# Five sums over chunks that end token half by token half, a shorter reciprocal root, and a norm folded into the next one's weights

### What does this kernel compute?

```python
h = h + merged @ w_out                                   # stage "out"
h = h + peer(rmsnorm(h, norm2_w), ...)                   # stages "pu", "pv"
x = rmsnorm(h, final_norm_w)                             # the first layer's last norm
x = x + 0.5 * rms_norm(swiglu(rms_norm(x, ffn1_pre_g), ffn1_w_gu, ffn1_w_down), ffn1_post_g)   # "gu1", "dn1"
x = x + rms_norm(mixer(rms_norm(x, mix_pre_g)), mix_post_g)                                     # "in2", "wo"
x = x + 0.5 * rms_norm(swiglu(rms_norm(x, ffn2_pre_g), ffn2_w_gu, ffn2_w_down), ffn2_post_g)   # "gu2", "dn2"

def rms_norm(x, g): return x * lax.rsqrt(jnp.mean(x * x, axis=-1, keepdims=True) + 1e-6) * g
```

### What does the change do?

The last two chunks of each of the five sums are taken together (`acc_tail`), in the order token half 0, first and second 512 features of token half 1. Squares, root and residual follow in the same pieces. The root has two Newton-like steps with other constants in place of three. The norm after "pv" is not applied ahead of the transposes: its weights go into the next norm's column weights, and both roots are computed together afterwards (`two_roots`). `turned` puts the transposes in other banks, and `split_unit` puts the product that spreads the root row into the middle of the second unit. The part of the weight stream that was made beside a sum's last chunk is made after the next norm. The last store is cut in three.

```diff
-            for k in range(4):
+            for k in range(2):                      # TensorE, "out"
                 pe.wait_ge(bt_done, k + 1)
-                acc_chunk(CH["out"] + k, CH["out"] + k, xh, xl, 2 * k, k == 0, k == 3)
+                acc_chunk(CH["out"] + k, CH["out"] + k, xh, xl, 2 * k, k == 0, False)
+            pe.wait_ge(bt_done, 4)
+            acc_tail(CH["out"] + 2, CH["out"] + 2, [(xh[:, 4:6], xl[:, 4:6]), (xh[:, 6:8], xl[:, 6:8])])
...
+            def acc_tail(c, cmod, halves, beside=None):
+                pe.wait_ge(w_low, c + 2)
+                def part(tt, nb):
+                    tok = slice(tt * P, tt * P + P)
+                    for j, (sh, sl) in enumerate(halves):
+                        slot = (cmod + j) % RING
+                        for k in range(2):
+                            o = (2 * k + nb) * 512
+                            ins = three(acc[:, 2 * tt + nb, :], (sh[:, k, tok], sl[:, k, tok]),
+                                        (wh[:, slot, o:o + 512], wl[:, slot, o:o + 512]),
+                                        False, j == 1 and k == 1)
+                    return ins
+                part(0, 0)
+                part(0, 1).then_inc(a_half, 1)
+                part(1, 0).then_inc(a_half, 1)
+                if beside is not None:
+                    beside()
+                part(1, 1).then_inc(c_done, 2)
...
+            def split_unit(c, u):
+                pe.wait_ge(w_low, c + 1)
+                pe.wait_ge(u_free, u + 1)
+                unit_tile(c % RING, u % 2, 0)
+                scale_row()
+                unit_tile(c % RING, u % 2, 1).then_inc(c_done, 1)
...
-            for j in range(4):
-                value_step(15, j, last=j == 3)
+            for j in range(2):                      # TensorE, "pv"
+                value_step(15, j)
+            pe.wait_ge(a_l, 64)
+            acc_tail(CV + 62, CV + 62, [(ah[:, j, :, :], al[:, j, :, :]) for j in range(2)],
+                     beside=lambda: turn_resid("pv", UN["gu1"], tts=(0,)))
...
             def add_norm(stage, scratch, factor=1.0):     # VectorE
-                v.wait_ge(c_done, CH[stage] + dict(_sizes)[stage])
-                weighted(scratch)
-                if factor != 1.0:
-                    link(v.tensor_scalar(rstd[:, :], rstd[:, :], factor, None, ALU.mult))
-                for tt in range(TT):
-                    next_resid(v.scalar_tensor_tensor(resid[:, tt, :], scratch[:, tt, :], rstd[:, tt:tt + 1],
-                                                      resid[:, tt, :], ALU.mult, ALU.add))
+                weights()
+                squares(1)
+                link(v.tensor_tensor(scratch[:, 0, :], acc_of(0), wb[:, :], ALU.mult))
+                mean(0, 1, factor=factor)
+                root(0, 1)
+                next_resid(...resid[:, 0, :]...)
+                for n in range(2):
+                    squares(1)
+                    ins = v.tensor_tensor(scratch[:, 1, half(n)], acc[:, 2 + n, :], wb[:, half(n)], ALU.mult)
+                ins.then_inc(wb_used, 1)
+                both_halves()
+                mean(1, 2, factor=factor)
+                root(1, 2)
+                for n in range(2):
+                    next_resid(...resid[:, 1, half(n)]...)
...
+            def two_roots():
+                v.wait_ge(r_ok, nr[0])
+                weigh(1)
+                v.engine_nop().then_inc(wb_used, 1)
+                squares(4)
+                k = ROOT ** 2
+                link(v.tensor_scalar(var[:, 0:2], ssq[:, 0:2], k / D, k * EPS, ALU.mult, ALU.add))
+                link(v.scalar_tensor_tensor(var[:, 2:4], var[:, 0:2], EPS, ssq[:, 2:4], ALU.mult, ALU.add))
+                root(0, 4)
+                spread_root(2)
...
-            def ffn(gu, dn, nf, w):
+            def ffn(gu, dn, nf, w, stage):                # VectorE
+                if stage == "pv":
+                    first_norm()
                 normed(w, UN[gu])
-                diagonal()
+                if stage == "pv":
+                    two_roots()
+                else:
+                    diagonal()
                 C, U = CH[gu], UN[gu]
+                ahead(C - 1)
...
-                for c in range(CH[dn], CH[dn] + 11):
+                for c in range(CH[dn], CH[dn] + 10):
                     ahead(c)
```

More of the change, by code:

```diff
@@ L64 @@
     _n0 += _n
-LAST_R = 2 * 5
+TAILS = ("out", "pv", "dn1", "wo", "dn2")
+R_OF = {"out": 0, "pv": 3, "dn1": 8, "wo": 11, "dn2": 14}
+HALF = D // 2
+ROOT = 1024.0 / 27.0
 GT = 8
@@ L118, in build_program @@
         gT = sb("gT", [P, 3, T], BF16)
[L119 to L125, removed]
+        ssq = sb("ssq", [P, 4])
+        var = sb("var", [P, 4])
+        nw_i = sb("nw_i", [P, 4], I32)
+        nw_a = sb("nw_a", [P, 4])
+        nw_b = sb("nw_b", [P, 4])
+        rstd = sb("rstd", [P, 4])
+        fcol = sb("fcol", [P, KD])
+        sb("shift_y", [P, 36])
         st = ExitStack()
@@ L255, in turned, with in_bank @@
         def turned(k, u):
-            return (acc[:, k, 0:T] if k < 4 else mb[:, k - 4, 0:T] if k < 6 else
-                    ub[:, 1 - u % 2, (k - 6) * T:(k - 5) * T])
+            bank = (mb[:, 0, :], mb[:, 1, :], ub[:, 1 - u % 2, :], acc[:, 0, :], acc[:, 1, :])
+            at = k % 2 * T if k >= 2 else 0
+            return bank[k if k < 2 else k // 2 + 1][:, at:at + T]
+        def in_bank(k):
+            return k + 1 if k < 2 else (k | 1) + 1
         raw_in = [sem(f"raw_in{k}") for k in range(RAW)]
@@ L284, in build_program @@
         sq_ok = sem("sq_ok")
-        half_ok = sem("half_ok")
+        a_half = sem("a_half")
+        t_ok = sem("t_ok")
         consts = sem("consts")
@@ L373, in _ @@
                 load(c, c % RAW)
-            for tt in range(TT):
-                sp.wait_ge(r_ok, LAST_R + tt + 1)
-                sp.dma_start(out[tt * P:tt * P + P, :], resid[:, tt, :]).then_inc(x_out, 16)
-            sp.wait_ge(x_out, 32)
+            for n, (tt, lo, hi) in enumerate(((0, 0, D), (1, 0, HALF), (1, HALF, D))):
+                sp.wait_ge(r_ok, R_OF["dn2"] + n + 1)
+                sp.dma_start(out[tt * P:tt * P + P, lo:hi], resid[:, tt, lo:hi]).then_inc(x_out, 16)
+            sp.wait_ge(x_out, 48)
         @block.gpsimd
@@ L405, in _ @@
             pool.dma_start(bgate[:, :], A["b_gate"]).then_inc(par1, 16)
+            pool.dma_start(fcol[:, :], A["fcol"]).then_inc(par1, 16)
             pool.dma_start(rb[:, :, :], A["rel"]).then_inc(rb_in, 16)
@@ L559, in read_acc, with square, square_resid, square_acc @@
                 last.then_inc(c_read, 1)
-            nsq, nr, nn = [0], [0], [0]
-            halves = [0]
-            def square(src, scratch, tt):
+            nsq, nn = [0], [0]
+            def square(src, scratch, col, scale=1.0):
                 if nsq[0]:
                     act.wait_ge(sq_ok, nsq[0])
-                act.activation(scratch[:, :], src, ACT.Square, accum_out=ssq[:, tt:tt + 1]).then_inc(sq_ok, 1)
+                act.activation(scratch[:, 0:src.shape[1]], src, ACT.Square, scale=scale,
+                               accum_out=ssq[:, col:col + 1]).then_inc(sq_ok, 1)
                 nsq[0] += 1
-            def square_resid(scratch, tt):
-                nr[0] += 1
-                act.wait_ge(r_ok, nr[0])
+            def square_resid(stage, tt, scratch):
+                act.wait_ge(r_ok, R_OF[stage] + (1, 3)[tt])
                 square(resid_of(tt), scratch, tt)
-            def square_acc(scratch):
+            def square_acc(stage, scratch):
+                h = 2 * TAILS.index(stage)
+                act.wait_ge(a_half, h + 1)
                 square(acc_of(0), scratch, 0)
-                halves[0] += 1
-                act.wait_ge(half_ok, halves[0])
-                square(acc_of(1), scratch, 1)
+                act.wait_ge(a_half, h + 2)
+                square(acc[:, 2, :], scratch, 1)
+                act.wait_ge(c_done, CH[stage] + dict(_sizes)[stage])
+                square(acc[:, 3, :], scratch, 2)
             def normed(w, u):
                 for k in range(KD):
-                    act.wait_ge(n_ps, nn[0] + (KD if k >= 6 else k + 1))
+                    act.wait_ge(n_ps, nn[0] + in_bank(k))
                     act.activation(xh[:, k, :], turned(k, u), ACT.Copy,
@@ L616, in _ @@
             read_acc(vc, "vc", banks=2, bank=mb)
-            act.wait_ge(par1, 48)
+            act.wait_ge(par1, 64)
             act.wait_ge(lam_s, 2)
@@ L704, in _ @@
             transposed(och, ocl, 4)
-            for c in range(CH["bd"] + 1, CH["bd"] + 6 + 4):
+            for c in range(CH["bd"] + 1, CH["bd"] + 6 + 3):
                 ahead(c)
-            for tt in range(TT):
-                square_resid(junk, tt)
+            act.wait_ge(r_ok, R_OF["out"] + 1)
+            square(resid_of(0), junk, 0)
+            for n in range(2):
+                act.wait_ge(r_ok, R_OF["out"] + 2 + n)
+                square(resid[:, 1, n * HALF:n * HALF + HALF], junk, 1 + n)
```

(269 more changed lines are left out.)

### What does the profiler show before the change?

The page is one execution under the profiler, slowest core; times in us unless marked ns, Lnnn a source line. Parts: engine busy times, 40 slices in busy tenths (PEclk is TensorE's granted clock), DMA queues, the critical chain, the costliest instruction groups (busy, mean ns, idle before and its releaser), DMA issues.

```text
span 1603.4 us, 27621 instructions
## 1 busy us (share of the span) xinstructions
PE 1509.8 (94%) x10710; PEld 1385.7 (86%) x10710; DVE 1128.7 (70%) x1590; ACT 728.9 (45%) x835; POOL 277.2 (17%) x306
## 2 busy tenths in 40 slices
PE   7998998999999999999999999989999896699997
PEld 7987886999999999998888888869998795599975
DVE  5556667599999888746676767767774675677743
ACT  4355652544454544544444444444343456244331
POOL 1100000000010111125565654600000100000000
PEclk9999999999999999999999999989999995799999
DMA  7633334366665777787787887854554450335551
GB/s 263 215 146 127 111 130 173 123 218 234 241 242 201 269 242 261 263 310 288 281 309 275 294 279 289 293 192 169 199 187 180 145 184 1 129 134 206 186 184 53
DMA packets 56291, 329.66 MB, mean 206 GB/s; under 512 B 7472, under 2 KB 7520, under 8 KB 24720
## 3 DMA queue, kind: packets, MB, share of 16 engines
q1 hardware_dynamic: 35856, 259.01, 45.5%
q0 software_dynamic: 20352, 69.47, 12.5%
HBM read 294.90 MB, written 33.55 MB: 205 GB/s over the span
## 4 chain that ended last, share of the span: by engine, by line
PE 55%; DVE 18%; DMA 14%; ACT 9%; issue 3%; SPq 0%; DVEq 0%; ACTq 0%
DMA raw<-in_wstream 14%; PE ub L1531 12%; PE ub L1533 12%; PE ub L1532 12%; DVE wl L878 9%; ACT wh L528 6%; PE acc L1531 4%; PE acc L1532 4%; PE acc L1533 4%; PE acc L1724 3%; ACT p_sb L629 1%; DVE s_sb L1050 1%; PE acc L1495 1%; PE acc L1594 1%; DVE esel L1227 0%
## 5 line engine op out<-in xcount | busy, mean ns | idle before, releaser
L878 DVE TENSOR_TENSOR wl<-raw,wh 128x2048 fp32r<-128x2048 f32 x245 | 587.3, 2398 | 330.6 <-ACT wh L528 329.2
L528 ACT CAST wh<-raw 128x2048 fp32r<-128x2048 f32 x245 | 467.6, 1910 | 382.5 <-DMA raw<-in_wstream 290.7
L1531 PE MATMUL ub<-xh,wh 128*128 128x256 f32 x2216 | 624.1, 282 | 5.8 <-DVE wl L878 5.8
L1532 PE MATMUL ub<-xl,wh 128*128 128x256 f32 x2216 | 617.1, 278 | 0.0
L1533 PE MATMUL ub<-xh,wl 128*128 128x256 f32 x2216 | 616.9, 278 | 0.0
L1531 PEld LDWEIGHTS ub<-xh,wh 128*128 128x128 f32 x2216 | 419.1, 189 | 12.7 <-DVE wl L878 6.2
L1533 PEld LDWEIGHTS ub<-xh,wl 128*128 128x128 f32 x2216 | 419.8, 189 | 0.0
L1532 PEld LDWEIGHTS ub<-xl,wh 128*128 128x128 f32 x2216 | 419.4, 189 | 0.1
L1531 PE MATMUL acc<-wh,ah 128*128 128x512 f32 x512 | 199.9, 390 | 1.0 <-issue 0.5
L1533 PE MATMUL acc<-wh,al 128*128 128x512 f32 x512 | 199.3, 389 | 0.0
L1532 PE MATMUL acc<-wl,ah 128*128 128x512 f32 x512 | 199.3, 389 | 0.0
(11 more groups left out here) (309 smaller groups left out, 1615.6 us busy)
## 6 DMA issues: line engine op xcount, KB each, us to landing
raw<-in_wstream SPq DMA_DIRECT2D x245, 1024.0 KB, 4.9
gates<-gst POOLq DMA_DIRECT2D x16, 1024.0 KB, 15.3
gl_in<-gates POOLq DMA_DIRECT2D x64, 256.0 KB, 5.1
hidden<-hid POOLq DMA_DIRECT2D x60, 256.0 KB, 4.6
hid<-hidden POOLq DMA_DIRECT2D x60, 256.0 KB, 5.0
resid<-in_x SPq DMA_DIRECT2D x2, 512.0 KB, 3.9
rb<-in_rel POOLq DMA_DIRECT2D x1, 1024.0 KB, 6.7
wb<-in_ffn_post_g POOLq DMA_DIRECT2D x2, 512.0 KB, 3.7
```

The source lines that it names most:

```text
L528: act.copy(wh[:, slot, :], raw[:, slot % RAW, :]).then_inc(w_high, 1)
L878: v.tensor_tensor(wl[:, slot, :], raw[:, slot % RAW, :], wh[:, slot, :].bitcast(F32), ALU.subtract).then_inc(w_low, 1)
L1531: pe.matmul(dst, sh, mh, start=first, stop=False)
L1532: pe.matmul(dst, sh, ml, start=False, stop=False)
```

### How long did it take before?

| | |
|---|---|
| time, median of 3 (lowest, highest) | 1606.91 us (1600.84, 1607.1) |
| profiled execution, its own time | 1604.93 us |
| span of the profiled execution | 1603.4 us |
| busy: TensorE, VectorE, ScalarE, GpSimd | 94%, 70%, 45%, 17% |
| mean granted TensorE clock | 0.968 of full speed |
| last matmul of the sum to the first of the next unit, "out" | 271.65 to 282.37: 10.7 us |
| the same, "pv" | 1068.10 to 1079.62: 11.5 us |
| the same, "wo" | 1395.59 to 1406.97: 11.4 us |
| last matmul of "dn2" to the end of the span | 1592.32 to 1603.4: 11.1 us |

### What was predicted before the run?

TensorE, busy for 94% of the span, was taken to set the pace. 27 us returned less 5 and 2.5 gave 19.5, with half a microsecond from the mixer's shorter root 20 us: 1586 us, range 1576 to 1598.

### What happened to the run time?

Run time stayed within half a per cent, down by 0.29%.

| | before | after |
|---|---|---|
| time, median of 20 (lowest, highest) | 1607.01 us (1600.84, 1614.77) | 1601.51 us (1595.82, 1607.86) |
| profiled execution, its own time; its span | 1604.93 us; 1603.4 us | 1607.74 us; 1606.2 us |

The ratio is 0.9971, 95% interval 0.9957 to 0.9985: faster by 0.3%, where 1.3% was forecast.

The account below looks back on a forecast made before the run.

Parts of the forecast that it names:

- 27 - 5 - 2.5 = 19.5: Whole kernel: 27 us returned at the sums' ends, less 5 for late weight parts and 2.5 for the expert tail.
- TensorE sets the pace: Whole kernel: TensorE is busy for 94% of the span and stands still at the sums' ends.
- The ends of the sums return 27 us: Ends of the five sums: shorter chains behind the last matmul return about 5 + 7.5 + 4.5 + 5.5 + 4.5 us.
- Paid back: After the sums: late weight parts cost 1 us at two places, 3 after the expert sum; its last activations about 2.5.
- The way to slower: Every junction: late weight parts stall TensorE over 6 us and loads never catch up, 1612 us; chance of slower 0.04.

### Why was the prediction wrong?

The prediction was 1586 us, and 1601.5 us were measured. The change acts on the ends of five large sums of matmuls: an output projection ("out"), the sum over the experts ("pv"), two down projections ("dn1", "dn2") and the mixer's output projection ("wo"). The main cause of the gap is that the change moved the stationary operands of three of them ("pv", "dn1", "dn2") by 32 bytes in SBUF, and their matmuls of 512 columns then followed each other every 233.3 ns instead of 226.7 ns. With only an unused pad tensor made eight elements longer, so that the buffers lay where they had been, the changed kernel took 1586.4 us, 0.9893 of the kernel before (0.9868 to 0.9917). With the pad made eight elements shorter in the kernel before, and nothing else, that kernel took 1617.5 us, 1.0082 of itself (1.0065 to 1.0098). Moving back only the operands of the expert sum, or only those of the two down projections, made just those sums fast again, at 0.9920 and 0.9937.

- **The step that failed** is the sum itself, "27 - 5 - 2.5 = 19.5". It has no term for the matmuls outside the five ends, so it took them to last as long as before, and gave no reason. The diff changes the sizes of tensors that lie ahead of their operands; the cut of it that is shown with the change leaves these lines out. What the runs showed in its place is 6.7 ns more on each of 2064 matmuls, 13.8 us, and 13 to 16 us in the time. The range, 1576 to 1598, had no room for a changed pace.
- **TensorE sets the pace.** Right, and more literally than it was meant: the three sums are over 2000 matmuls back to back, and their 13.8 us are more than half of what the ends of all five sums gave back.
- **The ends of the sums return 27 us.** Nearly right in sum: 24.2 us. The expert sum's end gave 9.0 us (7.5 forecast), "dn1" 4.2 (4.5), "wo" 5.4 (5.5), the last one 3.6 (4.5). "out" gave 2.0 instead of 5. There the forecast had the root of the first token half (128 of the 256 tokens) hidden under the last 24 matmuls; on VectorE the chain of that half ran from 269.47 to 274.31 us while the last matmul started at 271.89, and only then was the second half added.
- **Paid back: 5 us for weight parts made late, 2.5 us for the expert sum's last activations.** Right in sum. With the buffers put back, 24.7 us came back at the ends, read from last matmul to next product, and the span fell by 17.2 us, so 7.5 us went elsewhere. TensorE's waits of the kind that was named were 5.7 us of it in that profile: 2.1 us for the low part `al` of the expert sum's activations, 2.8 us in two waits and 0.8 us in one for scaled products that VectorE does behind the late weight parts. Another 0.8 us are the transposes that now stand inside the expert sum.
- **The way to slower** that was named, weight parts made late that never catch up, did not happen: TensorE's waits for scaled products behind them were at most 1.7 us at a time.

That the changed kernel with its buffers put back took the 1586 us of the forecast is partly luck. The kernel before took 1603.7 us beside it, less than the 1606.9 us that the forecast started from, so the gain was 17 us where 20 were forecast.

What is not settled: from first to last matmul the three sums lose 11.2 us between the profiles of the kernel before with the buffers here and there, and between those of the change 13.5 us. Of these, 1.6 us are nine matmuls at the start of "dn2" at a granted clock of 0.51 (the level of 1.2 GHz), where it was 1.00 in the profile with the buffers put back; TensorE had waited 2.7 us before them in both. The times differ by 13 to 14 us (the kernel before) and by 13 to 16 us (the change). Part of the rest is the pace of products of 256 columns, which differed by 4 us in one stage between two profiles of the same kernel; no run separates it. In the same way TensorE waited 2.7 and 2.9 us for VectorE's selection of experts in the two profiles of the change as it was, and not in the other five: in the two, the products of 256 columns between 315 and 400 us, ahead of that wait, came every 113.3 ns, in the others every 117.8 ns.

### What carries over to other kernels?

When a change adds, drops or resizes a tensor, compare the start address of every later operand with the one before, rounded as the build rounds them, and not the plain sum of sizes. When waits shrink and the span does not, count matmuls per microsecond in stretches that the change does not touch: a busy share of 100% at full clock hides a pace that is 3% off. A pad of a few unused bytes is the cheapest test of it.

### What did the runs show of the hardware?

- A matmul whose stationary operand starts at byte 144,256 of the partition (`ah`) went at 226.7 ns from start to start, at byte 144,224 at 233.3 ns, with moving operands and granted clock (1.00) the same; `fh` did the same at bytes 148,352 and 148,320. The loads of the stationary operand lasted 188 and 187 ns, so they did not grow. Only these two places of each operand were tried, so the rule behind it is open.
- Place is not all of it. A shorter sum of 512 columns, whose operands never moved, went at 228.9 or at 233.3 ns in two profiles of the same kernel. Two paces exist for products of 256 columns as well, 113.3 and 117.8 ns, with operands that never moved, and the first feed-forward changed from one to the other between the same two profiles. What sets it was not found.
- The Trainium skill, in "TensorE: Matmul & The Clock Gate", section "Wait — 56ns, not 53.3ns?", gives N ÷ 2.4 GHz + about 2.5 ns for back-to-back matmuls at full clock, 215.7 ns at 512 columns. No stretch measured here agrees: 226.7 to 233.3 ns, in rounded float32 with a new stationary operand for each.
- The Trainium skill, in "SBUF — State Buffer", section "Operand start alignment", has an operand start at a multiple of its element size. Both places keep that rule (4 bytes here), so it is not what decides the speed.
